# Chunks of heads and activations transposed by VectorE and a DRAM exchange in place of TensorE, and a rearranged end, in a two-block transformer kernel

## The diff under test

VectorE turns 31 more chunks of 512 columns by 256 tokens in 32x32 squares, and GpSimd exchanges them through two DRAM buffers in turn: 15 chunks of heads (5 of MLA, 4 of fox, 6 of the mixer) and 16 of activations (3 of o, 3 of x after the first FFN, the mixer's attention output, 3 of u, 3 of the merged chunks, 3 of x after the mixer). The fourth chunk of o, x and merged stays with TensorE. Each chunk was eight transposes of TensorE. Scores read keys straight from what has landed, in four-level patterns; ScalarE copies queries to rows first. The MLA steps stand at other group numbers, and the rotations of q and of the mixer's heads at other places. In the last unit of the kernel the last group's products are ordered by token half, and VectorE adds the residual and takes statistics of the first half under the products of the second. The final scaling of the last chunk is one operation per half, and the output leaves in halves of a chunk: SyncE issues the second half of every chunk and the first half of the last, GpSimd the other three.

```diff
-MLA_STEPS = [(5 * h + d, step, h) for h in range(HEADS)
-             for d, step in ((0, "heads"), (1, "scores"), (3, "probs"), (4, "values"))]
+EX_MLA, EX_FOX, EX_O = 0, 5, 9
+EX_FFN1 = EX_O + CHUNKS - 1
+EX_X1 = EX_FFN1 + FF_CHUNKS
+EX_MIX = EX_X1 + CHUNKS - 1
+EX_ATT = EX_MIX + 6
+EX_U = EX_ATT + 1
+EX_M = EX_U + 3
+EX_X2 = EX_M + CHUNKS - 1
...
+                sp.wait_ge(out_ready[1], c + 1)
+                sp.dma_start(out[P:2 * P, c * W:(c + 1) * W], xres[:, 1, c * W:(c + 1) * W]).then_inc(out_sent, 16)
+            sp.wait_ge(out_last, 1)
+            sp.dma_start(out[0:P, (CHUNKS - 1) * W:CHUNKS * W],
+                         xres[:, 0, (CHUNKS - 1) * W:CHUNKS * W]).then_inc(out_sent, 16)
+            sp.wait_ge(out_sent, 16 * (CHUNKS + 1))
+            sp.wait_ge(first_sent, 16 * (CHUNKS - 1))
...
+            def exchange(n, left, back):
+                pool.wait_ge(turned, n + 1)
+                pool.dma_start(turn_dram[n % 2], left.rearrange("p (q r) -> p q r", q=QUADS)).then_inc(turn_left, 16)
+                pool.wait_ge(turn_left, 16 * (n + 1))
+                if n:
+                    pool.wait_ge(turn_landed, 16 * QUADS * n)
+                if n == EX_FOX + 1:
+                    pool.wait_ge(rows_copied, 4)
+                for quad in range(QUADS):
+                    pool.dma_start(back[quad * QUAD:(quad + 1) * QUAD].rearrange("p (a r) -> p a r", a=QUADS),
+                                   blocks[n % 2][quad]).then_inc(turn_landed, 16)
+            for i in range(5):
+                exchange(EX_MLA + i, mla_turned[i], mla_back[i])
+            for i in range(4):
+                exchange(EX_FOX + i, fox_turned, fox_back[i])
...
+                pool.wait_ge(out_ready[0], c + 1)
+                pool.dma_start(out[0:P, c * W:(c + 1) * W], xres[:, 0, c * W:(c + 1) * W]).then_inc(first_sent, 16)
+            pool.wait_ge(first_sent, 16 * (CHUNKS - 1))
...
+                    if ends_by_half and final:
+                        pe.wait_ge(lo_ready, at.target("group", 1))
+                        for half in range(HALVES):
+                            for t in range(TILES):
+                                product(hi, whi, t, half)
+                            for t in range(TILES):
+                                product(lo, whi, t, half)
+                            for t in range(TILES):
+                                last = product(hi, wlo, t, half, stop=t == TILES - 1)
+                            last.then_inc((half_used, group_used)[half], 1)
+                        at.n["group"] += 1
+                        yield j
+                        continue
...
+            def exchanged(chunks=1):
+                at.n["ready"] += chunks
+                at.n["chunk"] += chunks
+            def head_rows(rows, head, tok):
+                return rows[:, head * SEQ + tok.start:head * SEQ + tok.stop]
+            def head_keys(back, head, keys):
+                squares = back.rearrange("p (a h k i) -> p k h a i", a=QUADS, h=HALVES, k=4)[:, head]
+                if keys.stop - keys.start == P:
+                    return squares[:, keys.start // P]
+                return squares
+            def landed(n):
+                pe.wait_ge(turn_landed, 16 * QUADS * (n + 1))
...
             def mla_step(step, h):
-                if step == "heads":
-                    job([(P, slice(half * P, half * P + P), q[:, half, h * QK:h * QK + NOPE]) for half in range(HALVES)]
-                        + [(P, slice(SEQ + half * P, SEQ + half * P + P), kv[:, half, h * 2 * P:h * 2 * P + P])
-                           for half in range(HALVES)])
-                    if h % 2 == 0:
-                        job([(P, slice(half * P, half * P + P), q_rope[:, half, h * ROPE:(h + 2) * ROPE])
-                             for half in range(HALVES)])
-                elif step == "scores":
-                    transposed()
-                    scores(lambda tok, keys: [(qkT1[:, tok], qkT1[:, SEQ + keys.start:SEQ + keys.stop]),
-                                              (qrT[:, tok], (krT_odd if h % 2 else krT_even)[:, keys])])
+                if step == "scores":
+                    if h == 0:
+                        transposed()
+                    landed(EX_MLA + 3 + h // 4)
+                    copied(3)
+                    scores(lambda tok, keys: [
+                        (head_rows(mla_rows[h // 4], h % 4, tok), head_keys(mla_back[3 + h // 4], h % 4, keys)),
+                        (head_rows(mla_rows[2], h // 2, tok), (krT_odd if h % 2 else krT_even)[:, keys])])
...
-                    if c and j == 3:
-                        transpose_chunk(o_sb, (c - 1) * W)
+                    if c and j == 7:
+                        exchanged()
...
+            def copy_rows(n, dest, back):
+                act.wait_ge(turn_landed, 16 * QUADS * (n + 1))
+                if copies[0]:
+                    act.wait_ge(rows_copied, copies[0])
+                copies[0] += 1
+                for half in range(HALVES):
+                    last = nc.scalar.activation(
+                        dest.rearrange("p (k h a i) -> p h k a i", k=4, h=HALVES, a=QUADS)[:, half],
+                        back.rearrange("p (a h k i) -> p h k a i", a=QUADS, h=HALVES, k=4)[:, half], ACT.Copy)
+                last.then_inc(rows_copied, 1)
...
+            def turned_hi(hi, tile, back, gain=None):
+                act.wait_ge(turn_landed, at.target("turn", 1, 16 * QUADS))
                 at.n["turn"] += 1
-                for half in range(HALVES):
-                    hi, back = h_half(tile, half)
-                    nc.scalar.activation(hi, back, ACT.Copy).then_inc(tr_hi, 1)
+                rows = back.rearrange("p (a h k i) -> p h k a i", a=QUADS, h=HALVES, k=4)
+                if gain is None:
+                    cols = slice(tile, tile + 4) if isinstance(tile, int) else bass.ds(tile, 4)
+                    for half in range(HALVES):
+                        nc.scalar.activation(
+                            hi[:, cols, half * P:(half + 1) * P].rearrange("p k (a i) -> p k a i", a=QUADS),
+                            rows[:, half], ACT.Copy).then_inc(tr_hi, 1)
+                else:
+                    for k in range(4):
+                        last = nc.scalar.activation(
+                            hi[:, tile + k, :].rearrange("p (h a i) -> p h a i", h=HALVES, a=QUADS), rows[:, :, k], ACT.Copy, scale=gains[:, gain + k:gain + k + 1])
+                        if k % 2:
+                            last.then_inc(tr_hi, 1)
...
+            def turned_lo(hi, lo, tile, back, gain=None):
+                dve.wait_ge(turn_landed, at.target("turn", 1, 16 * QUADS))
                 at.n["turn"] += 1
-                for half in range(HALVES):
-                    dve.wait_ge(tr_hi, at.target("chunk_job", 1))
-                    at.n["chunk_job"] += 1
-                    tok = slice(half * P, (half + 1) * P)
-                    last = nc.vector.tensor_tensor(
-                        h_lo[:, cols, tok].rearrange("p k (a i) -> p k a i", a=QUADS),
-                        h_back[:].rearrange("p a (h k i) -> p h k a i", h=HALVES, k=4)[:, half],
-                        h_hi[:, cols, tok].bitcast(F32).rearrange("p k (a i) -> p k a i", a=QUADS), ALU.subtract)
+                rows = back.rearrange("p (a h k i) -> p h k a i", a=QUADS, h=HALVES, k=4)
+                if gain is None:
+                    cols = slice(tile, tile + 4) if isinstance(tile, int) else bass.ds(tile, 4)
+                    for half in range(HALVES):
+                        dve.wait_ge(tr_hi, at.target("chunk_job", 1))
+                        at.n["chunk_job"] += 1
+                        tok = slice(half * P, (half + 1) * P)
+                        last = nc.vector.tensor_tensor(
+                            lo[:, cols, tok].rearrange("p k (a i) -> p k a i", a=QUADS), rows[:, half],
+                            hi[:, cols, tok].bitcast(F32).rearrange("p k (a i) -> p k a i", a=QUADS), ALU.subtract)
+                else:
+                    for k in range(4):
+                        if k % 2 == 0:
+                            dve.wait_ge(tr_hi, at.target("chunk_job", 1))
+                            at.n["chunk_job"] += 1
+                        for half in range(HALVES):
+                            tok = slice(half * P, (half + 1) * P)
+                            last = nc.vector.scalar_tensor_tensor(
+                                lo[:, tile + k, tok].rearrange("p (a i) -> p a i", a=QUADS), rows[:, half, k],
+                                gains[:, gain + k:gain + k + 1],
+                                hi[:, tile + k, tok].bitcast(F32).rearrange("p (a i) -> p a i", a=QUADS),
+                                ALU.mult, ALU.subtract)
                 last.then_inc(chunk_split, 1)
                 at.n["chunk"] += 1
-                at.n["ready"] = at.n["chunk"] - CHUNKS
+            def turn_chunk(dest, source):
```

(177 more changed lines are left out.)

297 lines of the change are left out of this document (166 added, 131 removed).

## The program it belongs to

```python
def _hybrid_layer(x, ...):
    h = _rms_norm(x, g_pre)
    proj = h @ w_in
    (q_lat, kv_lat, k_rope_raw, gate_mla,
     fq, fk, fv, f_logit, gate_fox) = jnp.split(proj, split_points, axis=-1)
    o_mla = _mla_branch(q_lat, kv_lat, k_rope_raw, g_q, w_uq, g_kv, w_ukv, cos, sin) * jax.nn.silu(gate_mla)
    o_fox = _fox_branch(fq, fk, fv, f_logit, b_forget) * jax.nn.silu(gate_fox)
    o = jnp.concatenate([o_mla, o_fox], axis=-1) @ w_out
    return x + _rms_norm(o, g_post)

def second_block(x, ...):
    for i in range(DEPTH):
        x = x + 0.5 * swiglu(rmsnorm(x, ffn1_norm[i]), ffn1_w_gate[i], ffn1_w_up[i], ffn1_w_down[i])
        x = x + hybrid_mixer(rmsnorm(x, mix_norm[i]), w_in[i], ...)
        x = x + 0.5 * swiglu(rmsnorm(x, ffn2_norm[i]), ffn2_w_gate[i], ffn2_w_up[i], ffn2_w_down[i])
    return rmsnorm(x, final_norm)
```

## Where the time went without the edit

| of the profiled execution | value |
|---|---|
| its own time; span in the trace | 2656.65 us; 2654.8 us |
| TensorE busy | 2637.2 us (99%) |
| VectorE, ScalarE, GpSimd busy | 1456.0 (55%), 1192.1 (45%), 88.8 us (3%) |
| granted TensorE clock | 0.998 |
| moved by DMA | 520.37 MB, 196 GB/s |
| chain of waits by line | L482 (acc) 95%, L509 (tr) 2%, L569 (s_ps) 1%, L592 (o_ps) 1% |
| one group of 12 products in the chain | 2.73 to 2.75 us |
| a rotation of q in the KV projection (VectorE) | 6 operations of 0.42 us |
| output after the last product | 2.10 MB, at about 400 GB/s while it runs |

### Its profile

How to read it: one execution, slowest core, us unless ns; L and a number is a source line. 1 busy time by engine, 2 the same in 40 slices (tenths; PEclk the granted TensorE clock), 3 DMA queues, 4 the chain that set the end, 5 groups by cost and what they waited for, 6 DMA issues and landing times.

```text
span 2654.8 us, 32291 instructions
## 1 busy us (share of the span) xinstructions
PE 2637.2 (99%) x12033; PEld 2193.1 (83%) x12033; DVE 1456.0 (55%) x1594; ACT 1192.1 (45%) x1362; POOL 88.8 (3%) x137
## 2 busy tenths in 40 slices
PE   9999999999999999999999999999999999999998
PEld 8888888788888888888888888888888888888886
DVE  7755565755555555555446655555655555555554
ACT  5544554444444444444444554444444444444333
POOL 0000000000000000000000300000000000000000
PEclk9999999999999999999999999999999999999999
DMA  7655656577777775657666446665567767777654
GB/s 217 195 159 169 194 160 192 157 223 213 221 217 218 218 216 191 191 191 232 195 191 182 145 145 188 191 191 191 185 207 207 227 205 222 213 221 228 192 189 151
DMA packets 266658, 520.37 MB, mean 196 GB/s; under 512 B 19435, under 2 KB 22345, under 8 KB 266313
## 3 DMA queue, kind: packets, MB, share of 16 engines
q1 hardware_dynamic: 257456, 489.88, 61.0%
q0 software_dynamic: 8608, 29.02, 3.6%
q10 hardware_dynamic: 504, 0.26, 0.0%
HBM read 505.45 MB, written 13.64 MB: 196 GB/s over the span
## 4 chain that ended last, share of the span: by engine, by line
PE 99%; DVE 1%; ACT 0%; issue 0%; DVEq 0%; POOL 0%; ACTq 0%; POOLq 0%
PE acc L482 95%; PE tr L509 2%; PE s_ps L569 1%; PE o_ps L592 1%; PE s_ps L545 0%; PE tr L805 0%; DVE act_lo L1257 0%; DVE stats L1294 0%; ACT act_hi L896 0%; DVE xres L1660 0%; DVE u L1839 0%; DVE xres L1650 0%; ACT lat L958 0%; DVE xres L1902 0%; DVE xres L1401 0%
## 5 line engine op out<-in xcount | busy, mean ns | idle before, releaser
L1225 DVE TENSOR_TENSOR wlo<-raw,whi 128x1024 fp32r<-128x1024 f32 x929 | 1133.0, 1224 | 1040.6 <-ACT whi L866 1033.8
L866 ACT ACTIVATE whi<-raw 128x1024 fp32r<-128x1024 f32 x929 | 978.9, 1057 | 1121.1 <-PE acc L482 1112.8
L482 PE MATMUL acc<-whi,act_hi 128*128 128x512 f32 (+1 forms) x2560 | 693.5, 393 | 0.4 <-ACT whi L866 0.4
L482 PE MATMUL acc<-whi,act_lo 128*128 128x512 f32 (+1 forms) x2560 | 682.7, 388 | 0.0
L482 PE MATMUL acc<-wlo,act_hi 128*128 128x512 f32 (+1 forms) x2560 | 682.3, 388 | 0.0
L482 PEld LDWEIGHTS acc<-whi,act_lo 128*128 128x128 f32 x2560 | 479.6, 188 | 100.5
L482 PEld LDWEIGHTS acc<-wlo,act_hi 128*128 128x128 f32 x2560 | 479.6, 188 | 99.5
L482 PEld LDWEIGHTS acc<-whi,act_hi 128*128 128x128 f32 x2560 | 471.9, 188 | 91.7 <-issue 0.6
L482 PE MATMUL acc<-whi,h_hi 128*128 128x512 f32 x704 | 188.4, 389 | 0.0
L482 PE MATMUL acc<-wlo,h_hi 128*128 128x512 f32 x704 | 188.2, 389 | 0.0
L482 PE MATMUL acc<-whi,h_lo 128*128 128x512 f32 x704 | 188.2, 389 | 0.0
(11 more groups left out here) (221 smaller groups left out, 1343.8 us busy)
## 6 DMA issues: line engine op xcount, KB each, us to landing
raw<-in_w_in SPq DMA_DIRECT2D x280, 512.0 KB, 3.8
raw<-in_ffn_w_gate SPq DMA_DIRECT2D x176, 512.0 KB, 4.4
raw<-in_ffn_w_up SPq DMA_DIRECT2D x176, 512.0 KB, 4.0
raw<-in_ffn_w_down SPq DMA_DIRECT2D x176, 512.0 KB, 4.7
raw<-in_w_out SPq DMA_DIRECT2D x64, 512.0 KB, 4.3
raw<-in_w_sg_out SPq DMA_DIRECT2D x24, 512.0 KB, 4.2
h_dram<-h_turned POOLq DMA_DIRECT2D x22, 512.0 KB, 3.2
h_back<-h_dram POOLq DMA_DIRECT2D x88, 128.0 KB, 5.3
```

Of the source, the lines that this page charges most:

```text
L482: return nc.tensor.matmul(pair[:, half, 0:width], left[:, k, half * P:(half + 1) * P], right[:, slot, t, 0:width], start=start, stop=stop, ...
L866: nc.scalar.activation(whi[:, slot, :, 0:width], raw[:, slot, :, 0:width], ACT.Copy).then_inc(hi_ready, 1)
L1225: nc.vector.tensor_tensor(wlo[:, slot, :, 0:width], raw[:, slot, :, 0:width], whi[:, slot, :, 0:width].bitcast(F32), ALU.subtract).then_in ...
```

## Timing with the edit

The kernel needs nearly the same time, 0.23% less.

The changed kernel takes 2651.03 us (median of 10 runs, 2647.99 to 2653.76) against 2657.18 us before: a ratio of 0.9977, 95% interval 0.9968 to 0.9986. It is 6.2 us faster, where 28 were forecast.

The account below looks back on a forecast made before the run. TensorE, 99% busy, was taken to bound the kernel. Gains of 27.0 (transposes), 0.9 (wait for u), 1.2 and 0.3 (end), less 1.5 of stalls, gave 27.9 us: 2657.2 to 2629.3 us, predicted as 2629, within 2622 to 2641.

Parts of the forecast that it names:

- a turn fits on VectorE behind the ring of four slots: Low halves take VectorE 1.22 us of each group's 2.73, mostly waiting for ScalarE, leaving room for 31 turns of about 1.25 us.
- The wait for u: In TensorE's chain, a 0.89 us wait before a transpose that goes elsewhere was to leave, gaining 0.9 us.
- The transposes' price: On TensorE, one transpose was put at 0.109 us, so removing 248 of them was to gain 27.0 us.
- The allowance of 1.5 us for stalls: In the KV projection's second unit, VectorE's splits, rotations and copy against 5.5 us of TensorE; with other bursts, 1.5 us lost.
- the way that was named as the strongest to a slower kernel: In-order VectorE delays low halves, each turn's 1.25 us reaching TensorE: 38.6 against 29.4 saved, 2666 us; chance of slower 0.03.
- Taking the first half's statistics under the last products: At the kernel's end, half of residual, statistics and aggregation done under the second half's products was to gain about 1.2 us.
- The rearranged scaling and issue of the output: At the kernel's end, the new order of final scaling and output issue was to gain only 0.3 us.
- The bytes at 400 GB/s: At the kernel's end, the 2.1 MB of output at some 400 GB/s was to stay as a cost.

## Review

### Why the prediction was wrong

**The main cause.** The prediction summed the work that leaves TensorE (248 transposes at 0.109 us) and took it that nearly all of it shortens the kernel, because a turn fits on VectorE behind the ring of four slots; it set 1.5 us against it for all stalls, and gave the consumers of the exchanged chunks no wait of their own. That step failed. The work left as counted, but TensorE then stood (waited) 16.2 us at nine unit starts that it had passed without a stop before. A unit is a run of weight groups for one chunk of output columns. At each of the nine, ScalarE and VectorE split into high and low halves an exchanged chunk (o, merged, or x after the mixer) in the last group of the unit, and TensorE waits for that split before the next unit's first product: the split ended up to 2.5 us after TensorE had run out. Doing nothing but these nine splits two groups earlier took the kernel from 2651.03 to 2628.93 us, 22.1 us, so these late splits are the cause of the measured outcome. How long the exchange through DRAM takes was not what TensorE waited for: at the stand that was followed, the data had landed before the late split began, and two groups earlier they were still in time, though ScalarE then waited for the three chunks of x (4.6 us in all, off TensorE's path). The code showed it: the splits moved from the fourth group of the unit (j == 3) to the eighth and last (j == 7), and TensorE's wait is at the start of the next unit. What a queue can bear on average was asked; where in the order its product is due was not.

The other half of the stand is TensorE's own wait. It covers every chunk counted so far, and none of the nine first products behind it reads the chunk in question. A wait placed ahead of the first product that does read it would be another cure; no run tried it.

**The clock makes a stand cost more.** In the profiled run the granted clock was 0.63 and 0.68 in the stretches behind two of the nine stands (2.4 GHz fell to 1.2 for most of them), for 1.7 and 1.9 us more. With the splits of o alone early one such stretch was left, behind the first of x's three stands (the 96 products after it took 23.62 us). With all nine stands gone the clock stayed full until the end. The page "TensorE: Matmul & The Clock Gate" of the Trainium skill (Part 1: The HAM clock gate) has the gate follow how busy TensorE has recently been; the trace agrees as far as both falls came behind a stand, of 2.54 and 1.89 us, while four other stands of the same two sizes had none. The spread of the runs may come from it: 5.8 us over 10 runs with the stands, 1.5 us over 4 without. Of those 10 runs the five shortest have a mean granted clock of 0.997 and the five longest 0.996, which fits; a run made to show it there is not.

**The account.** With the nine splits early the last product ends 29.4 us sooner than before (2613.7 against 2643.0). Of that, 27.0 are the transposes and 1.5 the waits for u; 0.9 stay unassigned. The changed kernel gives back 16.2 of stands, 3.6 of half clock and 0.2 to 0.3 in the first group behind each of the other seven stands (2.97 us for its 12 products instead of 2.75), 1.7 in all: 21.5, which is what the spans of the two kernels differ by (2648.3 and 2626.8). The end loses 1.4. What is left is 6.5, and so much do the spans before and after differ.

**The wait for u was counted once and was there twice.** The prediction took 0.9 us for TensorE's wait for VectorE's product u. In the chain of the kernel before, two chunks of u each show it:

```profile
1577.16 0.89 DVE u L1839 x2
...
1586.04 0.89 DVE u L1839 x2
```

From the start of such a wait to the end of the transposes behind it the chain takes 1.61 us, where a chunk without one takes 0.87, so the two were worth 1.5.

**The transposes' price was right, and the total came close by luck.** The prediction's price was 0.109 us each. With the nine splits early the part up to the first FFN, with 12 chunks taken out, gains 10.9 us against 96 times 0.109 = 10.5. That kernel is 28.1 us below before, and 27.9 were forecast, but not term by term: 1.5 of stalls did not come, u gave 0.6 more, 0.9 more came from no known term, and the end gave 2.9 less.

**The allowance of 1.5 us for stalls was laid in the wrong place.** It was for VectorE's load in the KV projection and other bursts. TensorE did not wait there at all in the changed kernel, though a chunk's turn took 1.38 us of VectorE instead of the 1.25 forecast. But the margin is thin: with 29 of the 31 added turns done twice, on top of the early splits, TensorE was 5.5 us behind after that stretch, and the kernel took 2642.95 us, 14.0 more. So the way that was named as the strongest to a slower kernel, each turn's time coming through to TensorE, was wrong for one turn per place and partly right for a second: the stretches with 18 of the 29 second turns lost nothing, those with the other 11 lost 13.3 us.

**The end lost 1.4 instead of gaining 1.5.** Taking the first half's statistics under the last products gave 0.9 us (1.2 forecast). The rearranged scaling and issue of the output, where SyncE issues five pieces and GpSimd three, was to give 0.3 and lost 2.3: from the last reciprocal on 10.1 us instead of 7.9. With SyncE issuing all eight pieces the kernel took 2626.92 us against 2628.93, both with the nine splits early. So 2.0 of the 2.3 come with GpSimd's issue. The bytes at 400 GB/s did stay, as the prediction said, and had moved 2.8 us before the end; it left out what the second issuer adds at the close of the program's block. The Trainium skill, "Trainium Kernel Development and Optimization", Key Constraints, says that DMAs issued from several engines share the same 16 DMA engines and that more issuers save only issue time. The runs agree and go further: the data left at about 400 GB/s before and after, and the second issuer was a loss.

**What stays open:** which engine is late at the block's close when GpSimd issues output, why only two of nine stands were followed by a half clock, and 0.9 us of the gain.

### What to carry to other kernels

When a step is moved off the engine that sets the time, check twice: that the new engine has room, and that its result, in that engine's own program order, is complete before the first instruction that waits for it. Put the consumer of a long transfer as early as its data land, and not in the last step: here one ring step ahead left 2.5 us of stands and two left none. Look too at whether the wait stands ahead of the instruction that needs the result, or earlier. Near the end of a program, let the queue that already issues the output issue all of it, unless a run shows otherwise.

### What the runs showed of the hardware

A stand of TensorE of 1.9 to 2.5 us can be followed by a stretch at half clock that costs another 1.7 to 1.9 us, and need not be: two of six stands of that size were in the profiled run. Output issued in part by GpSimd cost 2.0 us at the close of the program although all of its bytes had gone. A 128x128 float32 transpose among products cost TensorE 0.109 us at full clock, and reading keys in four-level patterns, in runs of 32 elements, did not slow the score products (four in 0.65 us before and after).
